# Where ScalarE issues the next layer's parameter rows: in pairs within eight feed-forward blocks, or sixteen in a row inside B's attention

**Profile.** The page is one execution under the profiler, slowest core; times in us unless marked ns, Lnnn a source line. Parts: engine busy times, 40 slices in busy tenths (PEclk is TensorE's granted clock), DMA queues, the critical chain, the costliest instruction groups (busy, mean ns, idle before and its releaser), DMA issues.

```text
span 2837.4 us, 44319 instructions
## 1 busy us (share of the span) xinstructions
PE 2665.1 (94%) x12974; PEld 2226.9 (78%) x12974; DVE 1563.7 (55%) x3226; ACT 1221.8 (43%) x2487; POOL 1.5 (0%) x6
## 2 busy tenths in 40 slices
PE   5999989999998989999979999899999989899998
PEld 4899977777776768888869998777777757788887
DVE  5454476544465556564655545765355556465745
ACT  4455544344543334242445555534445433343422
POOL 0000000000000000000000000000000000000000
PEclk9999999999999999999999999999999999999999
DMA  5212213222121322333332122221221213233332
GB/s 161 75 53 83 78 47 95 62 68 75 53 69 46 104 75 90 98 98 98 94 105 75 46 83 77 69 83 53 67 81 56 67 39 112 75 97 97 96 97 91
DMA packets 143546, 225.98 MB, mean 80 GB/s; under 512 B 14969, under 2 KB 69579, under 8 KB 142411
## 3 DMA queue, kind: packets, MB, share of 16 engines
q1 hardware_dynamic: 132585, 200.62, 23.4%
q10 hardware_dynamic: 10722, 22.45, 2.3%
HBM read 210.39 MB, written 12.65 MB: 79 GB/s over the span
## 4 chain that ended last, share of the span: by engine, by line
PE 77%; DVE 10%; issue 6%; ACT 5%; ACTq 1%; DVEq 1%; SPq 0%; DMA 0%
PE bank L504 60%; PE bank L704 5%; PE bank L534 5%; PE bank L694 5%; DVE s_wl L1296 2%; PE bank L748 1%; ACT s_wh L844 1%; PE bank L739 1%; DVE s_gTl L1629 1%; DVE s_work L1455 1%; ACTq L963 1%; PE bank L570 1%; ACT s_gTh L1025 1%; ACT s_work L1114 0%; DVE s_work L1396 0%
## 5 line engine op out<-in xcount | busy, mean ns | idle before, releaser
L1296 DVE TENSOR_TENSOR s_wl<-s_raw,s_wh 128x1024 fp32r<-128x1024 f32 (+2 forms) x376 | 453.9, 1208 | 430.3 <-ACT s_wh L844 427.5
L844 ACT ACTIVATE s_wh<-s_raw 128x1024 fp32r<-128x1024 f32 (+2 forms) x376 | 392.4, 1044 | 517.6 <-PE bank L504 464.5
L504 PE MATMUL bank<-s_hTh,s_wh 128*128 128x512 f32 x1216 | 525.6, 432 | 6.7 <-DVE s_work L1393 6.7
L504 PE MATMUL bank<-s_hTh,s_wl 128*128 128x512 f32 x1216 | 478.6, 394 | 0.0
L504 PE MATMUL bank<-s_hTl,s_wh 128*128 128x512 f32 x1216 | 478.3, 393 | 0.0
L504 PE MATMUL bank<-s_wh,s_hTh 128*128 128x512 f32 (+1 forms) x1088 | 469.5, 432 | 4.7 <-DVE s_early L1393 4.7
L504 PE MATMUL bank<-s_wh,s_hTl 128*128 128x512 f32 (+1 forms) x1088 | 426.7, 392 | 0.0
L504 PE MATMUL bank<-s_wl,s_hTh 128*128 128x512 f32 (+1 forms) x1088 | 425.6, 391 | 0.0
L504 PEld LDWEIGHTS bank<-s_hTh,s_wh 128*128 128x128 f32 x1216 | 231.4, 190 | 75.3 <-issue 23.9
L504 PEld LDWEIGHTS bank<-s_hTl,s_wh 128*128 128x128 f32 x1216 | 231.7, 191 | 67.5 <-issue 24.4
L1114 ACT ACTIVATE s_work<-s_work,s_stat 128x128 f32<-128x128 f32 (+3 forms) x320 | 167.4, 524 | 269.1 <-DVE s_work L1788 118.6
(11 more groups left out here) (184 smaller groups left out, 3363.7 us busy)
## 6 DMA issues: line engine op xcount, KB each, us to landing
s_raw<-in_w_in SPq DMA_DIRECT2D x168, 512.0 KB, 3.6
s_raw<-in_ffn_w_up SPq DMA_DIRECT2D x176, 256.0 KB, 2.9
s_raw<-in_ffn_w_down SPq DMA_DIRECT2D x44, 512.0 KB, 3.6
s_raw<-in_w_branch SPq DMA_DIRECT2D x32, 512.0 KB, 3.6
s_raw<-in_w_o SPq DMA_DIRECT2D x16, 512.0 KB, 3.7
x_keep<-s_work ACTq DMA_DIRECT2D x2, 2048.0 KB, 7.2
s_raw<-in_w_in SPq DMA_DIRECT2D x16, 256.0 KB, 3.0
gate_keep<-s_early ACTq DMA_DIRECT2D x4, 1024.0 KB, 4.4
```

What stands on the lines that cost most here:

```text
L504: last = mm(PJ[b][:, 0:width], st, mv, start=i == 0 and n == 1, stop=i == ntiles - 1 and n == 3 * chunks)
L844: a(wh[:, k % 3, 0:n], raw[:, s, 0:n], ACT.Copy).then_inc(*hi_split.up(own))
L1296: v.tensor_tensor(wl[:, k % 3, 0:n], raw[:, k % 2, 0:n], wh[:, k % 3, 0:n].bitcast(F32), ALU.subtract).then_inc(*tile_split.up(own))
```

**Timings so far.**

| | before |
|---|---|
| time, median of 3 (lowest to highest) | 2839.29 us (2838.62 to 2845.24) |
| the profiled execution's own time | 2839.23 us |
| its span | 2837.4 us |
| PE busy | 2665.1 us (94%) |
| DVE busy | 1563.7 us (55%) |
| ACT busy | 1221.8 us (43%) |
| granted TensorE clock, mean | 0.984 of full speed |
| chain that ended last | PE 77%, DVE 10%, issue 6%, ACT 5%, ACTq 1% |

**Reference program.**

```python
def hybrid_layer(x, pos, layer_idx, norm1_g, w_in, ...):
    h = rms_norm(x, norm1_g)
    (a_q, a_k, a_v, b_q, b_k, b_v, c_qkv, d_cq, d_ckv, d_kr, gates) = jnp.split(
        h @ w_in, _split_points(IN_SPLITS), axis=-1)
    ...
    ob = differential_attention(b_q, b_k, b_v, pos, b_q_norm, b_k_norm, ...)
    ...
    for i, o in enumerate((oa, ob, oc, od)):
        gate = jax.nn.sigmoid(gates[..., i * D_MODEL:(i + 1) * D_MODEL])
        merged = merged + gate * (o @ w_branch[i])
    x = x + merged @ w_o
    u = depthwise_conv(rms_norm(x, norm2_g) @ ffn_w_up, ffn_conv_w, ffn_conv_b)
    g, up = jnp.split(u, 2, axis=-1)
    return x + (jax.nn.silu(g) * up) @ ffn_w_down
```

**Change tried.** The sixteen issues leave the place between two gate blocks inside B's attention. In the feed-forward part each of the first eight up blocks now takes two of them, each at the step number `end - 8` of its block.

```diff
+from itertools import islice
...
                 yield from gates_out("gate0b", GATES, merged_sum.at(l, 12))
-                for dst, src in parameter_rows((DEPTH - 1) - l):
-                    act.dma_start(dst, src, allow_slow_non_contiguous=True).then_inc(*params_in.up())
                 n_ready[0] += 4
...
                 b = 0
+                next_rows = parameter_rows((DEPTH - 1) - l)
                 for g, size in enumerate(UP_GROUPS):
                     for i in range(size):
                         end = END[f"up{b}"]
+                        for dst, src in islice(next_rows, 2):
+                            yield end - 8
+                            act.dma_start(dst, src, allow_slow_non_contiguous=True).then_inc(*params_in.up())
                         for m in range(4):
                             yield end - 2.7 + m
                             src = ready()
```

**After the run.** The edit saved 0.82% of the run time.

The kernel takes 2818.64 us (median of 4 runs, 2817.21 to 2821.58), where it took 2840.72 us in the same comparison (median of 4, 2838.62 to 2845.24): 22.1 us less, a ratio of 0.9918 with a 95% interval of 0.9904 to 0.9932. That is inside the predicted range of 2809 to 2822 us.

The account below looks back on a forecast made before the run. ScalarE, not TensorE, was taken to bound the two stretches. Issue time to gaps, 20.4 to 22.2 us, plus slow restart, 1.8 us and somewhat more, made about 24 us, pairs counted free: 2839.3 - 24 = 2815 us, range 2809 to 2822.

Parts of the forecast that it names:

- the issue time lies on the chain of waits: B's attention, both layers: TensorE's gaps hang on ScalarE's sixteen issues; removing them gives 20.4 to 22.2 us.
- the lower bound: Both layers' stretches: least gain from moving the issues, their issue time, 2 x 10.2 = 20.4 us.
- The upper bound: Both layers' stretches: most gain before slow restart, TensorE's two gaps of 11.13 and 11.10 us, 22.2 us.
- The term for the slow restart: Behind each gap, eight matmuls take 2.08 us, before it 1.16: 1.8 us back from two groups, somewhat more from later matmuls.
- the sum of 24: Whole kernel: issue time or gaps in two layers plus slow restart, about 24 us less; nothing counted for the added pairs.
- the pairs are free in the feed-forward part: Up blocks: sixteen pairs of about 1.3 us fit in ScalarE's waits for TensorE, 3.8 us each; cost counted as nothing.
- The way to a slower kernel: Feed-forward: each pair delays a split TensorE awaits, 16 x 2.3 = 37 us paid, 2852 us; slower by over 0.3%: 0.02.
- opening claim: Two stretches around B's attention: the kernel is held by ScalarE, which has several jobs there, not by TensorE.

**Why the prediction was right, and where its sizes were off.**

**The main cause.** The time fell because ScalarE (ACT) no longer spends 10.2 us in a row issuing transfers at a place in its queue, inside B's attention, behind which VectorE and TensorE stand waiting for its next copy. TensorE's gap there shrank from 11.13 to 0.98 us in layer one and from 11.10 to 0.95 us in layer two. With the slow restart behind the gaps, the stretch of each layer around B's attention, measured between two fixed weight splits, became 11.65 and 13.04 us shorter. That it is ACT's time and not the transfers is shown by a kernel in which SyncE issued the same sixteen rows in one row, ending within 2 us of where ACT's burst had begun: the stretch took 166.29 us, as after the change (166.30 us; before 177.95 us).

**The claim that the issue time lies on the chain of waits, worth 20.4 to 22.2 us, held.** The prediction took the sixteen issues' 10.2 us in each layer for the least that comes back, and TensorE's whole gaps for the most. The gaps gave 2 x 10.15 = 20.3 us, practically the lower bound. The upper bound, the whole gaps, was never to be had: about 1 us of each is TensorE's wait for ScalarE's copy and VectorE's work behind it, which is there without the issues too.

**The term for the slow restart had the right cause and was a little small.** It was 1.8 us for two groups of matmuls and "somewhat more", at most 3.6 us (the sum of 24 less the lower bound of 20.4). The stretches gave 24.7 us and the gaps 20.3 us of it, so the rest gave 4.4 us: 1.5 in layer one and 2.9 in layer two. The two layers differ because the granted clock stayed at 0.50 for 2.7 us behind TensorE's restart in layer one and for 5.9 us in layer two; after the change it is 1.00 throughout both stretches. The forecast had read the 2.08 us of the first group, alike in both layers, and not how long the low clock lasted behind it.

**The claim that the pairs are free in the feed-forward part held.** That part of layer one was 402.04 us long before, 402.14 us with the pairs, and 402.16 us when no engine issued the rows at all. The pair looked at sits in a wait of 4.38 us for TensorE, and the weight splits around it keep their 5.44 us from one to the next. The way to a slower kernel, in which each pair would delay a split that TensorE waits for, did not arise: even sixteen in a row in the first up block held ACT for 9.53 us without a wait of TensorE, and cost 0.2 us. The likely reason, which no run tests alone, is what TensorE waits for: there it takes split weights, of which three buffers stand between ACT and TensorE, while the gap in B's attention ended with VectorE's evacuation behind ACT's copy, which no stock covers.

**The sum was 24 us, and 22.1 us were measured.** In the profiled executions 21.7 us of span are gone, 24.7 in the two stretches; the other 3.0 us were given back elsewhere. They come mostly from layer two between its start and B's attention, where no instruction of the change stands. Four weight tiles there take 54.21 us before and 57.38 us after. The mean granted clock over some 50 us of that work, in the kernel before and in the kernel after, is the last but two of the figures of these rows:

```profile
2010.00:2060.00 50.00, 46.00 (x253) 35.73 (x252) 18.95 (x41) 20.12 (x43) 0.00 (x0) 1.00 0.19 62
2000.00:2051.00 51.00, 47.27 (x243) 36.49 (x243) 18.31 (x39) 19.25 (x41) 0.00 (x0) 0.93 0.19 57
```

In the traces of the six other kernels, with the same code there, these tiles took 57.4 us three times, 54.2 us twice and 55.8 us once. So the clock dips there in some executions and not in others, and the change is not shown to cause it; what sets it off is open. As far as these two profiles show, the gain fell short of the sum through this part of layer two, and not through the sum's terms, which together came out 0.7 us too small.

**What the prediction did not see** is that either half of the change is enough. Its opening claim, that ScalarE and not TensorE holds the kernel in the two stretches, was too wide: ScalarE held it at one place of its queue. Eight pairs left inside B's attention, each behind an exponential, took 2816.16 us, and sixteen in a row in the feed-forward part 2818.51 us; what an issue inside B's attention costs depends on where in ACT's queue it stands. Ahead of the weight split and the copy at the end of a token tile ACT has no wait of its own, and there a single pair cost 0.9 us of layer one's stretch. Behind an exponential after which ACT waits 3.2 us, the row of sixteen delayed the next exponential by 6.7 us instead of 10.2. At these places a run of issues cost about its length less the wait that its engine has there; once a gap of TensorE came of it, the slow restart was added.

The page "DMA: Bandwidth & Descriptors" of the Trainium skill says, in its section "Issuing engines are not separate DMA queues", that initiating transfers on several engines at once saves only the time that it takes to initiate them, usually small beside the transfer. The runs agree with the first part: with SyncE issuing the row the stretch of layer one took 166.29 us, and with no rows issued at all 165.98 us, so beyond the issue time and the slow restart that hung on it almost nothing was there to save. How long a row takes to land no trace here lists, so the second part is not shown; but for this kernel the issue time was not small, since sixteen short rows held ACT for 10.2 us in each layer.

**What to carry to other kernels.**

Instructions that issue transfers count as no busy time, so look for them as idle time that ended by "issue" on an engine that computes. Here a burst cost about its length less the wait that the engine had at that place in its queue: put the issues, one or two at a time, behind an operation after which the engine waits for another, or where buffers stand between it and TensorE, or on an engine that does not compute. Price them by the stretch, from mark to mark in the trace, because kernels with the same code in a stretch agreed there to about a tenth of a microsecond, while whole runs of one kernel scattered by 2 to 9 us.

**What the runs showed of the hardware that was not expected.**

- An issue did not wait for the operation ahead of it on its engine: in the kernel with one pair at the old place, ACT's first issue started at 889.89 us, while the evacuation that began at 889.65 us still had 0.36 us to run. The pair, 1.1 us from its start to the next weight split, cost only 0.8 to 0.9 us of a stretch.
- The issue's price went with the form of the access more than with the bytes: a plain row of 0.2 to 1.5 KB took 0.23 to 0.25 us of ACT or SP and the convolution's bias of 22 KB 0.30 us, while the rows of 0.5 KB that read 64 values twice (the gains of the query and key norms of A, B and C) took 0.57 to 0.72 us.
- SyncE took as long over the row as ACT, 9.9 us against 10.2 us.
- The granted clock was 0.93 on the mean over 51 us of layer two in one execution and 1.00 over the same work in another, worth 3.2 us. TensorE's longest wait just ahead was 1.59 us in both.
- Behind gaps of 11.13 and 11.10 us the clock stayed at 0.50 for 2.7 us of TensorE's work in layer one and for 5.9 us in layer two.
